# A later start for one round's preparation and solve, and another place for one VectorE operation

### Which function is being tuned?

```python
def step(S, inp):
    r_t, w_t, k_t, v_t, a_t, b_t = inp
    sa = jnp.einsum('bhvk,bhk->bhv', S, a_t)
    S = S * w_t[:, :, None, :] + sa[..., None] * b_t[:, :, None, :] + v_t[..., None] * k_t[:, :, None, :]
    return S, jnp.einsum('bhvk,bhk->bhv', S, r_t)
```

### Which lines change?

Only the second round's `after` (its preparation and solve) begins six steps later, on every engine. On VectorE the spreading of the inverse moves two steps ahead in a block, before the masking, except in a round's first block (first pair, first half).

```diff
+SECOND = 6
...
-    afters = timed(*((AFTER + ROUNDS * b, after(b)) for b in range(8)))
+    afters = timed(*((AFTER + ROUNDS * b + (SECOND if b == 1 else 0), after(b)) for b in range(8)))
...
+                def inverse():
+                    finish(i // 2)
+                    v.wait_ge(*wkv_v["xt", i // 2])
+                    ln = hf * 4 + i % 2 * 2
+                    v.tensor_tensor(xbd[e_].rearrange("p e (c t) -> p e c t", c=4),
+                                    XTs[i // 2 % 2][:, :, ln:ln + 2].rearrange("p t e -> p e t").unsqueeze(
+                                        2).broadcast_to([128, 2, 4, 32]),
+                                    bm.rearrange("p (c t) -> p c t", c=4).unsqueeze(1).broadcast_to([128, 2, 4, 32]),
+                                    MUL).then_inc(*wkv_v(("xb", i, hf)))
+
                 if before:
                     v.wait_ge(*wkv_pe["s", *before, 3])
                 else:
                     v.wait_ge(*wkv_g["zero"])
+                early = hf == 1 or i % 2 == 1
+                if early:
+                    inverse()
                 yield
...
                 yield
-                finish(i // 2)
-                v.wait_ge(*wkv_v["xt", i // 2])
-                ln = hf * 4 + i % 2 * 2
...
+                if not early:
+                    inverse()
                 yield
```

### What did one profiled run look like?

One profiled execution on the slowest core, in us unless ns is written; L12 is line 12 of the kernel. 1 busy time (PEld: TensorE's weight loads), 2 busy tenths in 40 slices (PEclk: granted clock), 3 DMA queues, 4 the chain that ended last, 5 costly groups with the idle time before them and its releaser, 6 DMA issues.

```text
span 2989.6 us, 52247 instructions
## 1 busy us (share of the span) xinstructions
PE 2861.1 (96%) x20834; PEld 2560.1 (86%) x20834; DVE 2126.3 (71%) x3455; ACT 1564.7 (52%) x2611; POOL 771.5 (26%) x942
## 2 busy tenths in 40 slices
PE   8977999999999998899899999998999999999998
PEld 8867988888888888788788888997888888888887
DVE  7888887765777666777777776777676665566654
ACT  6445555543555555466555565555455444444443
POOL 0465422110111221665355550001021110011112
PEclk9898999999999999999999999999999999999999
DMA  6412555556555565322222223454555555655554
GB/s 255 134 43 93 171 188 194 186 176 193 203 190 189 175 198 193 127 89 93 89 93 93 93 98 113 151 184 155 169 186 194 185 194 170 206 191 191 185 176 153
DMA packets 79825, 475.33 MB, mean 159 GB/s; under 512 B 8224, under 2 KB 11296, under 8 KB 38304
## 3 DMA queue, kind: packets, MB, share of 16 engines
q1 hardware_dynamic: 76768, 459.66, 44.7%
q10 hardware_dynamic: 2816, 12.32, 1.2%
HBM read 465.66 MB, written 6.29 MB: 158 GB/s over the span
## 4 chain that ended last, share of the span: by engine, by line
PE 79%; DVE 11%; ACT 4%; POOL 3%; issue 3%; DMA 0%; SPq 0%; ACTq 0%; POOLq 0%; DVEq 0%
PE bank L727 36%; PE bank L731 23%; PE bank L729 6%; PE bank L730 5%; DVE m L1254 3%; ACT m L2184 1%; DVE m L1300 1%; POOL m L2919 1%; PE bank L1060 1%; POOL m L2915 1%; DVE m L1579 1%; PE bank L743 1%; PE bank L1064 1%; PE bank L1022 0%; PE bank L1171 0%
## 5 line engine op out<-in xcount | busy, mean ns | idle before, releaser
L731 PE MATMUL bank<-m,m 128*128 128x256 f32 x6864 | 1927.1, 281 | 0.0
L727 PE MATMUL bank<-m,m 128*128 128x512 f32 x4736 | 1647.9, 393 | 6.9 <-DVE m L2058 5.7
L1254 DVE TENSOR_TENSOR m<-m,m 128x1024 fp32r<-128x1024 f32 (+1 forms) x944 | 1072.4, 1145 | 576.3 <-ACT m L2184 569.7
L731 PEld LDWEIGHTS bank<-m,m 128*128 128x128 f32 x6864 | 1297.0, 189 | 0.2
L2184 ACT ACTIVATE m<-m 128x1024 fp32r<-128x1024 f32 (+1 forms) x944 | 911.4, 979 | 672.5 <-PE bank L731 649.1
L727 PEld LDWEIGHTS bank<-m,m 128*128 128x128 f32 x4736 | 890.1, 188 | 206.3 <-DVE m L2058 5.9
L729 PE MATMUL bank<-m,m 128*128 128x256 f32 x2128 | 632.2, 297 | 33.2 <-DVE m L1254 27.3
L730 PE MATMUL bank<-m,m 128*128 128x256 f32 x2128 | 602.6, 283 | 0.0
L729 PEld LDWEIGHTS bank<-m,m 128*128 128x128 f32 x2128 | 407.3, 191 | 57.3 <-issue 44.6
L730 PEld LDWEIGHTS bank<-m,m 128*128 128x128 f32 x2128 | 407.8, 192 | 1.4
L2895 POOL TENSOR_TENSOR m<-m,m 128x256 fp32r<-128x256 f32 x44 | 63.4, 1441 | 547.7 <-ACT m L2461 547.7
(11 more groups left out here) (388 smaller groups left out, 2900.0 us busy)
## 6 DMA issues: line engine op xcount, KB each, us to landing
m<-in_w_up SPq DMA_DIRECT2D x88, 1024.0 KB, 4.7
m<-in_w_down SPq DMA_DIRECT2D x128, 704.0 KB, 4.1
m<-in_w_gu SPq DMA_DIRECT2D x88, 1024.0 KB, 4.8
m<-in_w_out SPq DMA_DIRECT2D x48, 1024.0 KB, 5.1
m<-in_w_krv SPq DMA_DIRECT2D x48, 1024.0 KB, 4.8
m<-in_w_xbc SPq DMA_DIRECT2D x24, 1024.0 KB, 4.7
m<-in_w_z SPq DMA_DIRECT2D x16, 1024.0 KB, 4.8
m<-in_w_in SPq DMA_DIRECT2D x14, 1024.0 KB, 6.3
```

The source lines that it names most:

```text
L727: pe.matmul(bank.rearrange("p (a b) -> p a b", a=2), hi, x, start=kc == L.k0, stop=False)
L731: m = pe.matmul(ps, lo, x[:, 0, :], start=False, stop=last)
L1254: v.tensor_tensor(lo_of(k), raw_of(k)[0], hi_of(k).bitcast(F32), SUB).then_inc(*lo_v(("lo", k)))
```

### How fast was the old version?

| | |
|---|---|
| median time | 2995.12 us |
| profiled execution: its own time | 2991.41 us |
| profiled execution: span | 2989.6 us |
| TensorE (PE) busy | 2861.1 us, 96% |
| VectorE (DVE) busy | 2126.3 us, 71% |
| ScalarE (ACT) busy | 1564.7 us, 52% |
| GpSimd (POOL) busy | 771.5 us, 26% |
| PE share of the chain that ended last | 79% |

### What was expected?

TensorE was taken to set the time nearly everywhere. A gain of about 15.5 us, a loss of about 12.5 us and 1 us from the earlier spread made 4 us less: 2991 us, range 2981 to 3003 us.

### What happened to the run time?

About level: a run takes 0.22% more time than it did.

The changed kernel takes 3001.82 us (median of 9 runs, 2998.02 to 3004.08), the kernel before 2995.12 us (9 runs, 2990.3 to 2998.88). The ratio is 1.0022, with a 95% interval of 1.0013 to 1.0030: slower by 0.22%, some 6.6 us.

A forecast was written before the change was run, and what follows sets the result against it.

The forecast's parts named there:

- the first inverse is done before it is asked for, so that stall goes: Head of the second round's solve: starting six steps later was to remove VectorE's 10.22 us wait for GpSimd's first inverse.
- the old wait: In the kernel before, VectorE sits 10.22 us at the head of the second round's solve until GpSimd finishes the first inverse.
- the 15.5 us forecast as gain: Second round: 12.5 us of TensorE waits and perhaps 3 us at a lowered clock, to come back when VectorE's stall goes.
- TensorE's waits of 6.0 and 6.5 us: Second round: 6.0 us on its last preparation, then 6.5 us on a weight remainder owed by stalled VectorE; together 12.5 us.
- The new stall: Head of the third round's solve: VectorE waits about 14 us for the second inverse, costing about 12.5 us with the clock.
- cover 4 us of VectorE's wait: Third round's solve: TensorE, one to two steps ahead, may cover some 4 us of VectorE's stall and loses about 10 us.
- The earlier spread: Spreading the inverse before the masking: 0.7 us off the way to the waiting product, partly returned; counted as 1 us gain.
- The forecast's strongest other way: Third round's solve: TensorE stops almost at once, loses all 15 us and the clock; 3002 us. Slower by over 0.2%: 0.21.

### Why was the prediction wrong?

**The measured outcome.** The change made the kernel 6.6 us slower (1.0022, 1.0013 to 1.0030), where 2991 us, a gain of 4 us, had been forecast. The main cause is that the later start leaves the second round's inverse too few steps: 10 in place of 16 between the VectorE transposition that starts it and the one that fetches it at the head of the third round's solve. GpSimd took 45.8 us for it and was still at work while VectorE prepared the third round and when VectorE came for the inverse, after 43.1 us. VectorE's preparation ran slower beside it (4.25 us for six operations in place of 2.54), TensorE waited 3.16 us for a chunk's state update behind them and then ran 7 us at 0.51 of its full clock; VectorE waited 3.95 us for the inverse, and TensorE 1.27 us more. With GpSimd's second inverse cut to 16 of 31 columns, and all else as changed, both went and the kernel took 2993.62 us, 0.9991 of the kernel before: 9.3 us less.

**The step that failed: "the first inverse is done before it is asked for, so that stall goes".** It shrank and moved. VectorE came to the first block's spread, which needs this inverse, at 1259.81 us (the operation ahead of it began at 1258.34 and took 1.47), and the inverse ended at 1262.76: VectorE waited 2.99 us, and TensorE, which needed the spread, 7.69 us, with 5 us at 1.2 GHz behind it. Two things had been left out. In the kernel before, VectorE reached this spread at 1270.88 us; without the old wait it gets there sooner, and so does TensorE (the first block's transposes began at 1249.34 us, 14.1 us earlier):

```profile
1270.88 0.70 DVE L1886 TENSOR_TENSOR m<-m,m 128x256 f32<-128x256 f32 x1
```

And GpSimd finished later: with VectorE idle for 3 us at its end and not for 10, its first inverse took 52.5 us (1210.30 to 1262.76) and not 48.5 (1208.68 to 1257.20 before). By the runs, what the first inverse still cost is 6.0 us (2986.19 us with both inverses cut, 2993.62 us with the second alone, each by its ratio). Of the 15.5 us forecast as gain, 12.6 us were there to be had (the kernel before with its first inverse cut to 16 columns took 2983.33 us, 0.9958), and some 6.6 us were had.

The forecast's gain was also put together wrongly. It counts TensorE's waits of 6.0 and 6.5 us as one loss to VectorE's stall, but the first of them was over at 1247.16 us, when VectorE's idle time had only begun. That 12.6 us came back with the first inverse cut, near the 15.5 us, is in part luck: that cut also takes GpSimd's work away beside the preparation on which TensorE waited.

**The new stall had been forecast, with about the right loss by another way.** A wait of 14 us of VectorE and a loss of 12.5 us of TensorE were forecast from 10 steps at 3.36 us, the mean of the 16 steps before; VectorE's wait was 3.95 us and the loss 9.3 us. By the forecast's own rows the wait would have been 16.8 us and not 14, because the inverse ended 50.4 us after the transposition that starts it. The mean misleads: the last ten of these steps had taken 37.3 us, 3.7 us each, in the kernel before, and took 43.1 us in the changed one. The forecast let TensorE cover 4 us of VectorE's wait: it did cover the 3.95 us, but at half its clock, and it had lost 3.16 us before that wait began, to slow preparation beside GpSimd, which the forecast hadn't counted. With the later start alone VectorE's wait was 7.70 us, and the kernel took 3004.51 us, 1.0023 of the kernel before.

**The earlier spread gained nothing.** It was counted as a gain of 1 us; alone it took 2999.50 us, 1.0012 (1.0004 to 1.0021), 3.6 us slower. TensorE's waits for the spread, 5.3 us in five, did go, but its waits for the chunk's state update, later in the same block, rose from 5.1 to 9.3 us. And in the second half of a pair's positions the spread stands ahead of the mask that TensorE needs first: TensorE then waited 1.53 to 1.64 us for the mask where it had waited 0.57. In the traces the recurrence is about 1 us slower for it. The other 2.4 us stood there before 1200 us, ahead of everything that the edit moves; whether the edit brings them isn't shown.

**The sum, again by the runs.** 12.6 us to be had, less 6.0 us that the first inverse still cost, less 9.3 us for the second, less 3.6 us that came with the earlier spread, is a loss of 6.3 us, beside 6.6 us measured. The terms are differences between the same few runs, so that the sum tests one thing only: the changed kernel with both inverses cut should lie above the kernel before with its first inverse cut by what the earlier spread alone costs, and it does (3.9 and 3.6 us). Each difference of two ratios is uncertain by some 3 to 4 us, so that the agreement is closer than it has to be. The forecast's strongest other way, 3002 us from a stall that hits TensorE in full, came out in its time by luck: a smaller stall and a smaller gain.

**Rivals.** That the earlier spread was the main cause falls, because the later start alone is as slow (1.0023). That the later preparation itself takes the gain falls as the main cause, since with both inverses cut the changed kernel takes 0.9971 of the kernel before; but TensorE still waited 2.50 us for the first block's spread there, and the interval (0.9961 to 0.9981) leaves room for some of it.

The Trainium skill, in "SBUF — State Buffer", section "Who interferes with whom", says that a VectorE instruction with two SBUF inputs contends with a GpSimd instruction that reads SBUF, and that the one that comes second waits for the other. The traces agree in direction: VectorE's six operations of the third preparation, each with two inputs, took 0.60 to 0.82 us apiece in the changed kernel and 0.41 to 0.43 us with GpSimd's second inverse cut, and in the first inverse 13 of GpSimd's 62 column operations took over 1 us where VectorE was idle for the last 3 us, 10 where it sat idle for the last 10 us. No run here takes the contention alone away.

### What carries over to other kernels?

When a consumer is moved later so that it no longer waits, work out its new time from the schedule without the wait, since everything between comes sooner as well, and give the producer the time it takes beside busy engines. Ask also which operations of the consumer the producer will now run beside: here they slowed down, and TensorE paid for that before anyone waited for the inverse. A producer that must serve each round in turn has a budget in steps: here one round's start was moved and the next round's fetch was not, and 16 steps became 10 for 46 to 49 us of work. Before such a move, look up not only the wait that it frees but the next point at which the same producer is asked for.

### What did the runs show that was not expected?

GpSimd's 62 operations of one inverse took from 45.8 to 52.5 us. For the first inverse the time falls as VectorE's idle time at its end grows: 52.5 us with 3 us of it (three of the kernels), 50.4 us with 7 us (the start three steps later), 48.5 us with 10 us (two of them).

A wait of 7.69 us of TensorE was followed by 5 us at a granted clock of 0.50, though TensorE was busy 4.93 us of them.

A part that no edit touches was not the same in all traces. Between 176.5 and 181.5 us, in the first transformer block, the granted clock was 1.00 before and in the kernel before with its first inverse cut, but 0.50 to 0.65 in all six kernels with the edited block, and a run of 128x512 products went at a pair every 1.28 us where it had been 0.70 us. These six traces stand 1.5 to 5.2 us behind the kernel before from 300 to 1200 us, and the kernel before with its first inverse cut 1.5 us ahead. With one trace of each kernel, chance isn't excluded; if it goes with the edit, some 1.5 us of the 6.6 us have nothing to do with the recurrence.
